# Triangular inversions that keep 16-wide and 32-wide diagonal blocks packed, with their level products as 32x32 tiles

**Profile.** The page is one execution under the profiler, slowest core; times in us unless marked ns, Lnnn a source line. Parts: engine busy times, 40 slices in busy tenths (PEclk is TensorE's granted clock), DMA queues, the critical chain, the costliest instruction groups (busy, mean ns, idle before and its releaser), DMA issues.

```text
span 1662.9 us, 24850 instructions
## 1 busy us (share of the span) xinstructions
PE 1569.5 (94%) x10452; PEld 1392.9 (84%) x10452; DVE 1132.7 (68%) x1930; ACT 777.8 (47%) x1302; POOL 56.2 (3%) x52
## 2 busy tenths in 40 slices
PE   7999999999999999999999999888889899999998
PEld 7988888999889888888888899877789887886566
DVE  5576656655565766566555687757799868986876
ACT  4556444544454564444444465324321336645345
POOL 0000011000000010110000000101000000000000
PEclk9999999999999999999999999978999999999999
DMA  8553434655545543444555653100002046431133
GB/s 275 172 165 127 127 127 165 194 181 192 185 152 186 166 127 114 140 149 156 182 196 179 226 158 102 52 1 1 1 1 102 1 165 193 147 120 63 51 120 127
DMA packets 151179, 219.91 MB, mean 132 GB/s; under 512 B 6228, under 2 KB 110684, under 8 KB 150428
## 3 DMA queue, kind: packets, MB, share of 16 engines
q1 hardware_dynamic: 151068, 218.33, 40.8%
HBM read 217.25 MB, written 1.06 MB: 131 GB/s over the span
## 4 chain that ended last, share of the span: by engine, by line
PE 78%; DVE 14%; ACT 6%; DMA 1%; issue 1%; SPq 0%; DVEq 0%
PE bank L387 20%; PE bank L388 19%; PE bank L389 19%; PE bank L2072 4%; DVE weights_low L363 4%; PE bank L3423 2%; PE bank L2163 2%; PE bank L889 1%; ACT weights_high L350 1%; PE bank L3433 1%; PE bank L2349 1%; DVE place L2479 1%; PE bank L3384 1%; PE bank L2129 1%; DMA place<-w_in_dram 1%
## 5 line engine op out<-in xcount | busy, mean ns | idle before, releaser
L363 DVE TENSOR_TENSOR weights_low<-place,weights_high 128x1024 fp32r<-128x1024 f32 (+2 forms) x387 | 451.0, 1209 | 170.4 <-ACT weights_high L350 169.6
L350 ACT ACTIVATE weights_high<-place 128x1024 fp32r<-128x1024 f32 (+2 forms) x387 | 378.4, 1031 | 127.8 <-DMA place<-w_down_dram 41.5
L387 PE MATMUL bank<-hT_high,weights_high 128*128 128x256 f32 x1152 | 332.9, 289 | 2.9 <-DVE hT_low L484 2.0
L389 PE MATMUL bank<-hT_high,weights_low 128*128 128x256 f32 x1152 | 326.8, 284 | 0.0
L388 PE MATMUL bank<-hT_low,weights_high 128*128 128x256 f32 x1152 | 325.6, 283 | 0.0
L387 PEld LDWEIGHTS bank<-hT_high,weights_high 128*128 128x128 f32 x1152 | 218.9, 190 | 7.1 <-DVE hT_low L484 3.0
L388 PEld LDWEIGHTS bank<-hT_low,weights_high 128*128 128x128 f32 x1152 | 219.3, 190 | 0.6
L389 PEld LDWEIGHTS bank<-hT_high,weights_low 128*128 128x128 f32 x1152 | 218.3, 189 | 0.0
L2072 PE MATMUL bank<-place,place 128*128 128x128 f32 x624 | 87.2, 303 | 19.4 <-DVE place L2500 6.2
L2072 PEld LDWEIGHTS bank<-place,place 128*128 128x128 f32 x624 | 82.8, 214 | 25.1 <-issue 9.5
L388 PE MATMUL bank<-weights_low,branchT_high 128*128 128x512 f32 x256 | 101.7, 397 | 0.0
(11 more groups left out here) (425 smaller groups left out, 3273.6 us busy)
## 6 DMA issues: line engine op xcount, KB each, us to landing
place<-w_in_dram SPq DMA_DIRECT2D x48, 1024.0 KB, 5.3
place<-w_up_dram SPq DMA_DIRECT2D x32, 1024.0 KB, 5.4
place<-w_down_dram SPq DMA_DIRECT2D x32, 1024.0 KB, 4.9
place<-even_w_in_dram SPq DMA_DIRECT2D x17, 1024.0 KB, 5.2
place<-w_out_dram SPq DMA_DIRECT2D x16, 1024.0 KB, 5.1
place<-odd_w_in_dram SPq DMA_DIRECT2D x16, 1024.0 KB, 5.4
place<-w_branch_dram SPq DMA_DIRECT2D x12, 1024.0 KB, 5.0
place<-ple_gate_dram SPq DMA_DIRECT2D x8, 1024.0 KB, 5.4
```

Of the source, the lines that this page charges most:

```text
L350: nc.scalar.activation(high[:, lo:hi], self.raw[p % SLOTS][:, lo:hi], ACT.Copy).then_inc(*A("high", p, j))
L363: nc.vector.tensor_tensor(low[:, lo:hi], self.raw[p % SLOTS][:, lo:hi], high[:, lo:hi].bitcast(FP32), ALU.subtract).then_inc(*V())
L387: nc.tensor.matmul(out, left[0], right[0], start=first, stop=False)
L389: return nc.tensor.matmul(out, left[1], right[0], start=False, stop=last)
```

**Timings so far.**

| what | value |
|---|---|
| time, median of 3 runs | 1658.86 us (1658.41 to 1668.52) |
| span of the profiled execution | 1662.9 us |
| TensorE matmul busy | 1569.5 us (94%), 10452 instructions |
| TensorE weight load busy | 1392.9 us (84%), 10452 instructions |
| VectorE busy | 1132.7 us (68%), 1930 instructions |
| ScalarE busy | 777.8 us (47%), 1302 instructions |
| GpSimd busy | 56.2 us (3%), 52 instructions |
| chain that ended last, by engine | TensorE 78%, VectorE 14%, ScalarE 6%, DMA 1% |

**Computes.**

```python
def gated_delta_chunked(q, k, v, g, beta):
    ...
    kk = jnp.einsum('bhnid,bhnjd->bhnij', k_beta, k) * decay
    t_mat = jnp.where(strict, kk, 0.0) + jnp.eye(c, dtype=q.dtype)
    u = lax.linalg.triangular_solve(t_mat, v * beta[..., None], left_side=True, lower=True, unit_diagonal=True)
    w = lax.linalg.triangular_solve(t_mat, k_beta * jnp.exp(g)[..., None], left_side=True, lower=True, unit_diagonal=True)
...
def rwkv7_scan(r, w, k, v, a, b):
    def step(state, xs):
        r_t, w_t, k_t, v_t, a_t, b_t = xs
        sa = jnp.einsum('bhvk,bhk->bhv', state, a_t)
        state = state * w_t[:, :, None, :] + sa[..., None] * b_t[:, :, None, :] + v_t[..., None] * k_t[:, :, None, :]
        return state, jnp.einsum('bhvk,bhk->bhv', state, r_t)
...
```

**Modification.** The diagonal blocks are copied by ScalarE into a packed tile of 32 columns. After the substitution X and its transpose are kept as 32 columns for each matrix rather than 128. The levels are products of 32x32 tiles (16 or 32 columns wide): 32, 32, 16 and 16 of them for one inversion, where 40 products of 128x128 stood. Results leave PSUM by ScalarE copies; a block whose negative sign and identity are built into `halves` takes the place of the subtractions. The masks of the levels go, with GpSimd's and VectorE's work on them, and GpSimd makes one constant at the start. The solve takes the 64x64 blocks of `XT64` and the unmasked matrix. Products of constants stand only ahead of the first product of the levels; the 8 ahead of level 1 in the first delta inversion and the 12 in the last turn of RWKV are gone. One set of tiles serves all RWKV units, where there were two.

```diff
     causal = lambda off: np.where(off + p - np.arange(S)[None, :] >= 0, 0.0, NEG)
     out["causal"] = np.concatenate([causal(P), causal(0)[:, :P]], 1)
-    block = p // BLOCK == c // BLOCK
-    out["same"] = block
+    out["pair16"] = (p % 32 // BLOCK == np.arange(32)[None, :] // BLOCK)
+    out["pair32"] = (p % 64 // 32 == np.arange(64)[None, :] // 32)
+    out["which_half"] = (p % 32 // BLOCK == np.arange(2)[None, :])
+    out["minus_half"] = -1.0 * (p % 32 == np.arange(32)[None, :])
     out["unit"] = (p % BLOCK == np.arange(BLOCK)[None, :])
     out["select"] = np.concatenate([(p == c // BLOCK * BLOCK + kk) for kk in range(BLOCK)], 1)
     for d, (incl, strict) in enumerate((((c >= p), (c > p)), ((c <= p), (c < p)))):
         out[f"rk_mask{d}"] = np.concatenate([-1.0 * strict, incl, strict, incl], 1)
-        out[f"diagonal{d}"] = strict & block
-        for b in LEVELS:
-            m = (p // (2 * b) == c // (2 * b)) & (c // b % 2 == 1) & (p // b % 2 == 0)
-            out[f"level{d}_{b}"] = m if d == 0 else m.T
     out["head_sel"] = (p // 64 == np.arange(2)[None, :])
 
     rel = S - 1 - np.arange(REL_W)
...
         self.db_tok, self.dk_tok = self.lora[:, 0, :], self.lora[:, 1, :]
-        X, NX, XT, masked = (take(8, P) for _ in range(4))
-        rows = split(k.words_at(k.top - 4 * 8 * P, BLOCK * 8 * BLOCK), BLOCK, 8, BLOCK)
+        wide = [take(BLOCK, 8, BLOCK), take(8, 32), take(8, 32), take(8, 32), take(8, 32), take(8, 3 * BLOCK), take(8, 64)]
+        self.halves = wide[5]
         self.U, self.work, self.rhs = take(WB), take(WB), take(WB)
-        self.inverse_dn = Inverse(X, NX, XT, masked, rows, self.U)
+        self.inverse_dn = Inverse(wide, self.U)
         self.state = take(WB)
         body_at = k.top
         self.cw = split(cols[:, 0:60], DN_CONV, 12)
...
         ins.then_inc(*T("rows", *tag, g))
 
 
-def level_tensor(k, e, v, tag, i, warm=0):
-    X, XT, NX, masked = v.X, v.XT, v.NX, v.masked
-    for g in range(2):
-        four_tensor(k, ("nx", *tag, i, g), lambda j: masked[:, 4 * g + j, :], lambda j: X[:, 4 * g + j, :],
-                    ("masked", *tag, i), ("x", *tag, i, g), warm=0 if g else warm)
-    for g in range(2):
-        if i == 0:
-            four_tensor(k, ("xnx", *tag, i, g), lambda j: XT[:, 4 * g + j, :], lambda j: NX[:, 4 * g + j, :],
-                        ("free", "nx", *tag, i, g), ("xt", *tag, i, g))
-        four_tensor(k, ("xnxT", *tag, i, g), lambda j: NX[:, 4 * g + j, :], lambda j: XT[:, 4 * g + j, :],
-                    ("free", "nx", *tag, i, g), ("xt", *tag, i, g))
+def sixteens(d):
+
+    lo, hi = slice(0, BLOCK), slice(BLOCK, 2 * BLOCK)
+    return (lo, hi) if d == 0 else (hi, lo)
+
+
+def halves_of_four(d):
+
+    return slice(BLOCK * (1 - d), BLOCK * (3 - d)), slice(BLOCK, 2 * BLOCK)
+
+
+def thirty_twos(d):
+
+    return [[slice(at, at + 32) for at in ((g, g + 32) if d == 0 else (g + 32, g))] for g in (0, 64)]
+
+
+def level16_product_tensor(k, v, tag, NT, warm=0):
+
+    nc, T = k.nc, k.T
+    first, _ = sixteens(tag[1])
+    b = k.claim("nx16", *tag, warm=warm)
+    T.wait_ge(("NT_made", *tag), ("x16", *tag))
+    for u in range(8):
+        for at in range(0, P, 32):
+            rows = slice(at, at + 32)
+            ins = nc.tensor.matmul(b[rows, u * BLOCK:(u + 1) * BLOCK], NT[rows, u, rows], v.X[rows, u, first], start=True, stop=True)
+    ins.then_inc(*T("nx16", *tag))
+
+
+def level16_tensor(k, v, tag, warm=0):
+
+    nc, T = k.nc, k.T
+    four, _ = halves_of_four(tag[1])
+    _, then = sixteens(tag[1])
+    b = k.claim("xnx16", *tag, warm=warm)
+    T.wait_ge(("free", "nx16", *tag), ("halves_set",))
+    for u in range(8):
+        for at in range(0, P, 32):
+            rows = slice(at, at + 32)
+            ins = nc.tensor.matmul(b[rows, u * BLOCK:(u + 1) * BLOCK], v.halves[rows, u, four], v.XT[rows, u, then], start=True, stop=True)
+    ins.then_inc(*T("xnx16", *tag))
+
+
+def level32_product_tensor(k, v, tag, NT, warm=0):
+
+    nc, T = k.nc, k.T
+    b = k.claim("nx32", *tag, warm=warm)
+    T.wait_ge(("x32", *tag))
+    for u in range(8):
+        for first, then in thirty_twos(tag[1]):
+            ins = nc.tensor.matmul(b[then, u * 32:(u + 1) * 32], NT[first, u, then], v.X[first, u, :], start=True, stop=True)
+    ins.then_inc(*T("nx32", *tag))
+
+
+def level32_tensor(k, v, tag, warm=0):
+
+    nc, T = k.nc, k.T
+    b = k.claim("xnx32", *tag, warm=warm)
+    T.wait_ge(("free", "nx32", *tag))
+    for u in range(8):
+        for first, then in thirty_twos(tag[1]):
+            ins = nc.tensor.matmul(b[first, u * 32:(u + 1) * 32], v.NX[then, u, :], v.XT[then, u, :], start=True, stop=True)
+    ins.then_inc(*T("xnx32", *tag))
 
 
 def halves_in_order(d):
...
     return (lo, hi) if d == 0 else (hi, lo)
 
 
-def solve_tensor(k, v, tag, inv, which, rhs, U, work, width, fill, *ready, warm=(0, 2, 2)):
+def solve_tensor(k, v, tag, inv, NT, which, rhs, U, work, width, fill, *ready, warm=(0, 2, 2)):
 
     nc, T = k.nc, k.T
     first, then = halves_in_order(tag[1])
-    whole = slice(0, P)
-    steps = ((v.XT, rhs, whole, whole, ready), (v.masked, U, first, then, [("solved", *tag, 0)]),
-             (v.XT, work, then, then, [("solved", *tag, 1)]))
-    for j, (mats, right, rows, out, wait) in enumerate(steps):
+    inverse, own = (lambda u, rows: v.XT64[rows, u, :]), (lambda u, rows: NT[rows, u, then])
+    steps = ((inverse, rhs, ((first, first), (then, then)), ready), (own, U, ((first, then),), [("solved", *tag, 0)]),
+             (inverse, work, ((then, then),), [("solved", *tag, 1)]))
+    for j, (left, right, blocks, wait) in enumerate(steps):
         b = k.claim("solve", *tag, j, warm=warm[j])
-        T.wait_ge(("xt", *inv, 2, 0), ("xt", *inv, 2, 1), ("masked", *inv, 2), *wait)
+        T.wait_ge(("xt64", *inv), *wait)
         for i, u in enumerate(which):
-            ins = nc.tensor.matmul(b[out, i * width:(i + 1) * width], mats[rows, u, out], right[rows, i, :], start=True, stop=True)
+            for rows, out in blocks:
+                ins = nc.tensor.matmul(b[out, i * width:(i + 1) * width], left(u, rows), right[rows, i, :], start=True, stop=True)
         ins.then_inc(*T("solve", *tag, j))
         fill()
...
     if d:
         gate.finish()
         k.ring = 8
-    for i in range(len(LEVELS) - 1):
-        level_tensor(k, e, e.inverse_dn, inv, i, warm=((5, 8), (11, 0))[d][i])
+    level16_product_tensor(k, e.inverse_dn, inv, e.NT, warm=(5, 11)[d])
+    level16_tensor(k, e.inverse_dn, inv)
+    level32_product_tensor(k, e.inverse_dn, inv, e.NT)
+    level32_tensor(k, e.inverse_dn, inv)
     rhs4, U4, work4 = (split(a, 4, P) for a in (e.rhs, e.U, e.work))
     state = lambda h: e.state[:, h * P:(h + 1) * P]
     for step in range(TT):
...
 
 
 def rwkv_tensor(k, e):
-    for n in range(len(RK_UNITS) + 1):
-        if 0 < n < len(RK_UNITS):
+    v, last = e.inverse_rk, len(RK_UNITS)
+    for n in range(last + 1):
+        tag, NT = ("rk", *RK_UNITS[n - 1]), e.M[(n - 1) % 2][:, :, 0, :]
+        if n:
+            level16_product_tensor(k, v, tag, NT, warm=16 if n == 1 else 0)
+        if 0 < n < last:
             matrices_tensor(k, e, n, range(0, 4))
         if n:
-            level_tensor(k, e, e.inverse_rk[(n - 1) % 2], ("rk", *RK_UNITS[n - 1]), 0, warm=16 if n == 1 else 0)
-        if 0 < n < len(RK_UNITS):
+            level16_tensor(k, v, tag)
+        if 0 < n < last:
             matrices_tensor(k, e, n, range(4, RK_HEADS))
         if n:
-            level_tensor(k, e, e.inverse_rk[(n - 1) % 2], ("rk", *RK_UNITS[n - 1]), 1, warm=12 if n == len(RK_UNITS) else 0)
+            level32_product_tensor(k, v, tag, NT)
             pair_sums_tensor(k, e, n - 1, "a_sums")
-        if n < len(RK_UNITS):
-            rows_tensor(k, e, e.inverse_rk[n % 2], ("rk", *RK_UNITS[n]), RK_UNITS[n][0], warm=4 if n == 1 else 0)
+            level32_tensor(k, v, tag)
+        if n < last:
+            rows_tensor(k, e, v, ("rk", *RK_UNITS[n]), RK_UNITS[n][0], warm=4 if n == 1 else 0)
         if n:
             solved_tensor(k, e, n - 1)
 
...
     fill()
 
 
-def compact_vector(k, v, tag, NT, d, *ready):
+def compact_vector(k, v, tag):
 
     nc, V = k.nc, k.V
-    over = lambda name: k.table(name).unsqueeze(1).to_broadcast([P, 8, k.table(name).shape[1]])
-    V.same("NT_made", *tag)
-    V.wait_ge(*ready)
-    nc.vector.tensor_tensor(v.XT, NT, over(f"diagonal{d}"), ALU.mult).then_inc(*V())
+    unit = k.table("unit").unsqueeze(1).to_broadcast([P, 8, BLOCK])
+    in_half = k.table("which_half")
+    V.wait_ge(("diagonal", *tag))
+    nc.vector.scalar_tensor_tensor(v.compact, v.diagonal[:, :, 0:BLOCK], in_half[:, 0:1], unit, ALU.mult, ALU.subtract).then_inc(*V())
     V.wait_ge(V)
-    nc.vector.tensor_reduce(v.compact, v.XT.rearrange("p u (b c) -> p u c b", c=BLOCK), AX.X, ALU.add).then_inc(*V())
-    V.wait_ge(V)
-    nc.vector.tensor_tensor(v.compact, v.compact, over("unit"), ALU.subtract).then_inc(*V("compact", *tag))
```

(176 more changed lines are left out.)

11 lines of the change are left out of this document (6 added, 5 removed).

**After the run.** The changed kernel took 1622.74 us, median of 4 runs (1619.4 to 1626.15), beside 1661.4 us (1658.41 to 1668.52, 4 runs) for the kernel before. The two profiled executions differ by 42.1 us (1662.9 and 1620.8).

The account below looks back on a forecast made before the run. TensorE was taken to bound the middle RWKV turns, VectorE the first and last. Gains of 6 (middle turns), 6, 3 and 1 (first, last, opening compaction) and 3 us (delta inversions) sum to 19: 1,659 less 19 is 1,640 us, range 1,627 to 1,655.

Parts of the forecast that it names:

- TensorE bounds the middle turns: Middle RWKV turns: TensorE limits them, as the products of the two levels stand back to back, 9.7 us together.
- A small product costs 32 to 35 ns an instruction: Level products on TensorE: 192 instructions with 32-column weights at 32 to 35 ns, 6.1 to 6.7 us where 9.7 stood.
- The solve's doubled instructions cost 0.4 us: First step of the solve on TensorE: its instructions double, adding 0.4 us.
- The two middle turns together gain 6 us: Two middle RWKV turns: net 2.8 us less in each, 6 us together.
- The two delta inversions gain 1.5 us each, from VectorE's shorter head and little from the levels: Delta inversions, serial chains with hops: 1.5 us less each from VectorE's shorter head, little from the levels, 3 us together.
- The granted clock: Around all six inversions: clock falls to half, matmuls behind take 10 us for 5, 30 us in all; slower, chance 0.03.
- The first turn with levels: First RWKV turn with levels, limited by VectorE: 6 us less on the path from VectorE's lost work.
- the opening compaction: Opening compaction of the RWKV part: 1 us less on the path from VectorE's lost work.
- the last stretch: Last RWKV turn, limited by VectorE: 3 us less on the path from VectorE's lost work.

**Why the time fell twice as far as predicted.**

**The main cause.** TensorE's four products of the levels took 2.83 us in a middle RWKV turn where 9.71 us stood, and the first step of the solve 1.15 us for 1.90. When products of the identity gave about 7 us of TensorE's time back in each of the two middle turns, the turns went from 25.24 and 24.18 us to 31.50 and 29.72, the lengths before the change (31.72 and 29.77), with VectorE's masks and subtractions still gone. So TensorE's shorter small products are the cause of 12.1 of the 33.5 us by which the scans became shorter between the two profiles, and by its timeline of another 4.4 us in the second delta inversion. In the first delta inversion most of the 8.7 us has another cause: VectorE no longer comes late to its part of the levels.

The scans gained 14.5 us more than the 19 us forecast: 6.1 in the two middle turns, 11.9 in the two delta inversions up to their solves and 2.6 in the first and last stretch of RWKV, less 6.0 in the stretch behind the second delta inversion, which became 5.0 us longer where 1 us less was forecast. The rest of the 39 us, about 5, lies outside the scans and has no cause shown.

**TensorE bounds the middle turns: right.** The prediction said so from products standing back to back, and putting TensorE's time back showed it. It took VectorE to be clear of the end there; it is not by much. With three products over 128x1024 (3.6 us) back on VectorE, these turns grew by 2.1 and 1.3 us, 0.9 of the 2.1 by a lower clock.

**A small product costs 32 to 35 ns an instruction: wrong, the step that failed first.** The prediction drew a line through loads of 114 ns (128 columns) and 62 ns (64 columns), both taken from runs of products on one and the same tile, and came to 6.1 to 6.7 us for the levels of one inversion; they took 2.83 us. (The line through these two points gives 36 to 37 ns, 7.0 us, so the estimate was below its own rule, and still more than twice too high.) It priced a product as if its neighbours lay on the same tile: the kernel goes round the tiles of the array, and instructions on different tiles overlap. With nothing but the loops turned round, so that neighbours lay on one tile, the same products cost 30 and 34 ns an instruction and 5.97 us a turn, close to the forecast. That this kernel took 1640.97 us, the forecast time of 1,640, is luck in part, as it also had a lower clock in the first turn (0.66 for 0.87). The Trainium skill, page "TensorE: Matmul & The Clock Gate", section "Part 3: Packing small matmuls", tells to address the array in 32x32 tiles and "run multiple matmuls concurrently in the same array"; the trace agrees, with 11 ns for 30.

**The solve's doubled instructions cost 0.4 us: wrong in sign,** by the same oversight. Its first step became 0.75 us shorter, as the two 64x64 tiles are used in turn.

**The two middle turns together gain 6 us: they gained 12.1.** The two terms above save TensorE 7.6 us in a turn; the turns became 6.5 and 5.6 us shorter, as TensorE now waits 0.81 and 1.59 us for VectorE at their ends.

**The two delta inversions gain 1.5 us each, from VectorE's shorter head and little from the levels: the second failure.** From their rows to their solves they became 8.7 and 6.2 us shorter, and neither part of the reason holds. The head gained nothing: from the masked matrix to the rows 3.6 us passed in the first inversion before the change and 4.0 after, 3.7 and 3.7 in the second, since the ScalarE copies that replaced VectorE's product and reduce take 1.7 us and in the first wait for ScalarE's other work. All of the gain came behind the substitution.

In the second inversion it came from the levels. Their products, nearly back to back before:

```profile
1156.78 10.85 PE L2072 MATMUL bank<-place,place 128*128 128x128 f32 x80 [3.43 <-DVE place L2493]
...
1169.10 1.13 PE L2163 MATMUL bank<-place,place 128*128 128x128 f32 x8 [0.80 <-DVE place L2677]
```

and after, four groups of 1.05 to 1.07 us with hops between them, though at half clock:

```profile
1142.96 1.05 PE L2154 MATMUL bank<-place,place 32*32 32x16 f32 x64 [8.13 <-DVE place L2557]
...
1146.33 1.07 PE L2179 MATMUL bank<-place,place 32*32 32x32 f32 x32 [0.88 <-DVE place L2557]
...
1150.84 1.97 PE L2212 MATMUL bank<-place,place 64*64 64x128 f32 x16
```

From the first level product to the solve 12.3 us became 7.9, 4.4 us less; the spread and the transpose ahead of them give the other 1.7.

In the first inversion the timeline of the kernel before shows that VectorE came to its subtractions late, at 1,062.88 us, with TensorE idle for 3.14 us behind it, since it first had 10.3 us of other work (operations of the token shift, L2416, and cuts of the next weights, L363), part of it beside a mask of GpSimd:

```profile
1052.90 1.88 DVE L2416 SCALAR_TENSOR_TENSOR place<-place,place,place 128x256 f32<-128x256 f32 x4
...
1054.70 4.16 DVE L363 TENSOR_TENSOR weights_low<-place,weights_high 128x1024 fp32r<-128x1024 f32 x2
...
1055.23 2.55 POOL L3193 TENSOR_TENSOR place<-place,place 128x1024 f32<-128x1024 f32 x1 [18.60 <-PE bank L2072]
...
1058.78 1.91 DVE L2416 SCALAR_TENSOR_TENSOR place<-place,place,place 128x256 f32<-128x256 f32 x4
1060.60 2.35 DVE L363 TENSOR_TENSOR weights_low<-place,weights_high 128x1024 fp32r<-128x1024 f32 x2
1062.88 2.48 DVE L2510 TENSOR_TENSOR place<-place,bank 128x512 f32<-128x512 f32 x4
...
1063.70 5.68 PE L2072 MATMUL bank<-place,place 128*128 128x128 f32 x32 [3.14 <-DVE place L2510]
```

The change moves three of the five pieces of that work behind VectorE's part of the levels. With all five put back ahead of it, the way to the solve grew by 4.1 us. The change also takes GpSimd's masks away: the first pair of cuts took 4.16 us beside one and 2.35 without, 1.8 us. The spread and the transpose are 1.6 us shorter (2.48 to 0.88), and from VectorE's last part of the levels to the solve 1.2 us less passes (8.1 to 6.9). Together with the 4.1 us of the order these make up the 8.7 us; the 4.1 is shown by a run, the others are read from the two timelines. With GpSimd's products put back beside both levels, which lengthens more of VectorE's work than the masks did before the change, the same way grew by 2.8 us. The Trainium skill, page "GPSIMD Engine Reference", section "1. Specifications", lists GpSimd's SBUF interfaces as shared with VectorE, with contention when a VectorE instruction has two SBUF inputs. The trace agrees: the shift operations and the cuts have two, and beside GpSimd's products groups of them took 1.45 to 2 times as long.

**The granted clock: named only as the way to slower, and its cost was left out of the sum.** It fell in more than one place. Behind the second delta inversion the mean was 0.76 where it had been 1.00, in the last stretch of RWKV 0.75 for 0.89, in the first delta inversion 0.87 for 0.95; in the two middle turns, with matrices between the levels, it stayed at 1.00. What this costs is read best behind the second inversion, which gained 6.2 us up to its solve and lost 5.0 behind it: 8 matmul instructions there took 1.97 us that had taken 1.08. With only the order of VectorE's work in the first delta inversion changed, the mean over the same 32 us was 0.73 for 0.57 and the way from the rows to the new state 47.7 us for 52.0, so it isn't shown that the missing large products or constants caused the halving. The prediction's 5 us for each of six inversions, 30 us, was far too much: the middle turns show no loss at all.

**The first turn with levels (-6.9 for -6), the opening compaction (3.5 to 2.6 us for -1) and the last stretch (-4.7 for -3): right within 2 us.** With VectorE's masks back, the first turn grew by 3.2 us and the last stretch by 4.0, so VectorE bounds them as predicted.

**What to carry to other kernels.**

Price a group of small matmuls by what stands next to each on the array: going round four tiles it cost 11 ns an instruction here, staying on one tile 30 ns, with the same work. Read a wait behind an engine not only for that operation but for everything that the engine was given ahead of it; moving other work behind the dependent step was worth 4.1 us of the first inversion's 8.7. And where a serial stretch is made of small products, look at the granted clock of the stretch behind it before counting the gain.

**What the runs showed of the hardware.**

- Matmuls on 32x32 tiles in four row positions wrote different partitions of one PSUM bank in turn at 11 ns an instruction (64 in 0.72 us, weight loads included). The Trainium skill, page "TensorEngine Tiling (Array Packing)", section "Gotcha 1: PSUM Pressure", has it that different row tiles cannot access the same PSUM bank simultaneously. The run doesn't show whether two were in it at the same instant; sharing it did not keep an instruction from taking 11 ns where it takes 30 on a single tile.
- At full clock, with four tiles in turn an instruction took 11 ns (16 columns), with two 22 ns (32 columns), with one 30 and 34 ns (16 and 32 columns).
- At the halved clock 64 instructions of a level-16 product took 1.05 us for 0.72, 1.5 times, where 8 instructions with 128 columns took 1.97 us for 1.08, 1.8 times.
- Groups of VectorE operations with two SBUF inputs took 1.45 to 2 times as long beside GpSimd's product. It was not spread evenly over them: of the pair of cuts beside the mask, before the change, the first took 1.22 us and the second 3.02, and the second ended 1.07 us after GpSimd did.
- The mean granted clock of the 32 us around the second delta inversion was 0.57, 0.57, 0.58, 0.68, 0.73, 0.79 and 0.85 in the changed kernel and its six variants; three of the variants (0.57, 0.58 and 0.73) run the same instructions as the changed kernel in this inversion.
